# A mixer's meta strips turned in one transposition, and another order of steps at the begin of the inverse

## What was changed

Four strips of 16 columns are copied or scaled by GpSimd into one tile `metas` (at columns 0, 32, 64, 96): k, v of the attention, and the two strips of p, which GpSimd multiplies by the reciprocal of the row sum in VectorE's place. One transposition of that tile, in "turn p", takes the place of four; the ones in "turn" and "turn v" go. ScalarE's copies of the turned strips all move behind it, into "f pt". GpSimd issues the row DMA of the next head after the strips. The wait for p's turned strips now frees `fv`, too.

In TensorE's list "turn" moves from 84 to 85. In VectorE's list "qk" moves behind "level 0", "fox bias" from 72 to 107, ahead of "level 1", "silu z" from 76 to 121, behind "mask 4", and "y lo" from 72 to 110 of the next head; for the last head it stays.

```diff
+        META_AT = {"k": 0, "fv": 32, "fox0": 64, "fox1": 96}
+        metas = mt("metas", [P, P])
...
-            (28, "columns"), (80, "k sum"), (84, "turn"), (87, "qk"), (88, "kk"), (96, "fq sum"), (97, "transpose"),
+            (28, "columns"), (80, "k sum"), (85, "turn"), (87, "qk"), (88, "kk"), (96, "fq sum"), (97, "transpose"),
...
-            (68, "silu", "k"), (71, "unit k"), (72, "g diff"), (72, "fox bias"), (76, "silu", "z"), (84, "decay b"),
-            (86, "b mat"), (92, "qk"), (96, "level", 0), (98, "mask", 1), (99, "q dec"), (103, "unit fq"),
-            (105, "unit fk"), (108, "level", 1), (112, "inverse turned", 1), ...
+            (68, "silu", "k"), (71, "unit k"), (72, "g diff"), (84, "decay b"),
+            (86, "b mat"), (96, "level", 0), (96, "qk"), (98, "mask", 1), (99, "q dec"), (103, "unit fq"),
+            (105, "unit fk"), (107, "fox bias"), (108, "level", 1), (112, "inverse turned", 1), ...
-            ... (120, "mask", 4), (127, "level", 4), (127, "meta", 0),
+            ... (120, "mask", 4), (121, "silu", "z"), (127, "level", 4), (127, "meta", 0),
-            (182, "y"), (184, "y lo"))
+            (182, "y"), (184, "last y lo"), (222, "y lo"))
...
+            def k_meta(n):
+                if n > 1:
+                    gp.wait_ge(sem("fox p turned"), n - 1)
+                else:
+                    gp.wait_ge(sem("cleared"), 19)
+                gp.wait_ge(sem("unit k"), n)
+                gp.tensor_copy(metas[:, 0:META], kT[:, 0:META]).then_inc(sem("meta copied"), 1)
+
+            def fox_metas(n):
+                b, turn = head_tile("fv", n)
+                gp.wait_ge(tile_free[b], turn + 2)
+                at_ = META_AT["fv"]
+                gp.tensor_copy(metas[:, at_:at_ + META], fv[:, 0:META]).then_inc(sem("meta copied"), 1)
+                gp.wait_ge(sem("row inv"), n)
+                for t in range(2):
+                    at_ = META_AT[f"fox{t}"]
+                    gp.tensor_scalar(metas[:, at_:at_ + META], f_p[:, F_AT[t]:F_AT[t] + META], f_inv[:, t:t + 1], None,
+                                     ALU.mult).then_inc(sem("meta copied"), 1)
...
             for n in range(1, HEADS + 1):
+                k_meta(n)
                 meta_coefficients(n)
+                gp.wait_ge(sem("meta coef"), 32 * n)
+                fox_metas(n)
                 if n < HEADS:
                     head_rows(n + 1)
-                gp.wait_ge(sem("meta coef"), 32 * n)
... (pe_turn)
-                for c, (t0, w) in enumerate(CHUNKS[:2]):
-                    mm = pe.transpose(bank[3][0:w, 0:P] if c else bank[3][0:w, 2 * P:3 * P], kT[:, t0:t0 + w], ident)
-                mm.then_inc(sem("k turned"), 1)
+                t0, w = MAIN[0]
+                pe.transpose(bank[3][0:w, 0:P], kT[:, t0:t0 + w], ident).then_inc(sem("k turned"), 1)
... (pe_turn_v)
-                for c, (t0, w) in enumerate(CHUNKS):
-                    o = bank[3][0:w, (c - 1) * P:c * P] if c else bank[3][0:w, 2 * P:3 * P]
-                    mm = pe.transpose(o, fv[:, t0:t0 + w], ident)
+                for c, (t0, w) in enumerate(MAIN):
+                    mm = pe.transpose(bank[3][0:w, c * P:(c + 1) * P], fv[:, t0:t0 + w], ident)
... (pe_turn_p)
-                pe.transpose(bank[4][0:META, 0:P], f_p[:, 0:META], ident)
-                pe.transpose(bank[4][0:META, P:2 * P], f_p[:, F_AT[1]:F_AT[1] + META],
-                             ident).then_inc(sem("fox p turned"), 1)
+                pe.wait_ge(sem("meta copied"), 4 * n)
+                pe.transpose(bank[4][:, 0:P], metas[:, :], ident).then_inc(sem("fox p turned"), 1)
... (act_turned)
-                act.activation(k_dec_m[0:META, :], bank[3][0:META, 2 * P:3 * P], ACT.Copy,
-                               scale=to_last[0:META, 0:1]).then_inc(sem("k dec"), 1)
... (act_f_v)
-                act.activation(f_v_m[0:META, :], bank[3][0:META, 2 * P:3 * P], ACT.Copy).then_inc(sem("fox v"), 1)
... (act_f_pt)
-                act.activation(f_pt_m[0:META, :], bank[4][0:META, 0:SEQ], ACT.Copy).then_inc(sem("fox pt"), 1)
+                turned = {x: bank[4][a:a + META, 0:P] for x, a in META_AT.items()}
+                for t in range(2):
+                    act.activation(f_pt_m[0:META, t * P:(t + 1) * P], turned[f"fox{t}"],
+                                   ACT.Copy).then_inc(sem("fox pt"), 1)
+                act.activation(f_v_m[0:META, :], turned["fv"], ACT.Copy).then_inc(sem("fox v"), 1)
+                act.wait_ge(sem("cols"), 6 * n)
+                act.activation(k_dec_m[0:META, :], turned["k"], ACT.Copy,
+                               scale=to_last[0:META, 0:1]).then_inc(sem("k dec"), 1)
... (dve, before the first head: `metas` joins the tiles that are cleared; dve_soft)
-                    o = f_p[:, F_AT[t]:F_AT[t] + FW[t]]
+                    o = f_p[:, F_AT[t] + META:F_AT[t] + FW[t]]
```

## What the kernel has to compute

```
gated delta rule:  q,k = l2norm(silu(conv(.))), v = silu(conv(.)), chunks of the sequence
    a = strictly lower part of (k beta) k^T * decay;  w = (a + 1)^-1 [v beta, k beta e^g]
    v_new = w_val - w_key S;  o = (q e^g) S + (q k^T * decay) v_new
    S = S e^g_last + (k e^(g_last - g))^T v_new;  y_a = rms_norm(o) * silu(z)
forgetting attention:  q,k = rms_norm(.), c = cumsum(log_sigmoid(f))
    p = softmax(q k^T / sqrt(128) + c_i - c_j, causal);  y_b = p v
mix = sigmoid(gate_a) * (y_a W_a) + sigmoid(gate_b) * (y_b W_b);  h = h + mix W_out
```

## The kernel as it stood

| what | value |
|---|---|
| median of 3 runs | 2766.52 us (2764.97 to 2766.84) |
| the profiled execution | 2765.66 us, span 2763.9 us |
| granted TensorE clock | 0.999 of full speed |
| busy share of the span | PE 99%, PEld 89%, DVE 73%, ACT 51%, POOL 10% |
| chain that ended last | PE 95%, DVE 2%, ACT 1%, issue 1% |

### Profiler output for the unedited kernel

The page is one execution under the profiler, slowest core; times in us unless marked ns, Lnnn a source line. Parts: engine busy times, 40 slices in busy tenths (PEclk is TensorE's granted clock), DMA queues, the critical chain, the costliest instruction groups (busy, mean ns, idle before and its releaser), DMA issues.

```text
span 2763.9 us, 50784 instructions
## 1 busy us (share of the span) xinstructions
PE 2731.6 (99%) x17645; PEld 2460.9 (89%) x17645; DVE 2016.8 (73%) x3665; ACT 1408.5 (51%) x2437; POOL 289.8 (10%) x259
## 2 busy tenths in 40 slices
PE   7999999999999999999999999999999999999998
PEld 7999999999999888888888888888888998888887
DVE  7887888788788666567765665756777777788876
ACT  6556655655565443444443443534545555445553
POOL 0000000000000000004700000000370001500014
PEclk9999999999999999999999999999999999999999
DMA  6444444444444555556555555555555444544445
GB/s 218 151 154 139 155 140 158 138 148 152 146 149 137 183 182 190 189 184 220 176 197 188 184 192 183 193 194 182 196 179 175 165 168 160 184 166 143 145 156 182
DMA packets 130235, 472.74 MB, mean 171 GB/s; under 512 B 15136, under 2 KB 15136, under 8 KB 129952
## 3 DMA queue, kind: packets, MB, share of 16 engines
q1 hardware_dynamic: 126144, 457.37, 49.1%
q0 software_dynamic: 3936, 13.34, 1.6%
HBM read 468.40 MB, written 2.25 MB: 170 GB/s over the span
## 4 chain that ended last, share of the span: by engine, by line
PE 95%; DVE 2%; ACT 1%; issue 1%; DMA 0%; DVEq 0%; ACTq 0%; SPq 0%
PE bank L317 41%; PE bank L318 21%; PE bank L319 7%; PE bank L321 7%; PE bank L320 7%; PE bank L818 1%; PE bank L864 1%; PE bank L873 1%; DVE w_lo L293 1%; PE bank L1088 1%; PE bank L1248 0%; PE bank L930 0%; PE bank L1165 0%; ACT w_hi L287 0%; PE bank L1264 0%
## 5 line engine op out<-in xcount | busy, mean ns | idle before, releaser
L293 DVE TENSOR_TENSOR w_lo<-raw,w_hi 128x1024 fp32r<-128x1024 f32 x862 | 1058.1, 1252 | 136.6 <-ACT w_hi L287 132.5
L287 ACT ACTIVATE w_hi<-raw 128x1024 fp32r<-128x1024 f32 x862 | 896.1, 1052 | 433.6 <-PE bank L318 421.6
L317 PE MATMUL bank<-ya,w_hi 128*128 128x512 f32 x1792 | 625.3, 393 | 0.7 <-DVE h L2209 0.7
L317 PE MATMUL bank<-ux,w_hi 128*128 128x512 f32 x1744 | 621.1, 398 | 0.1
L318 PE MATMUL bank<-ya,w_lo 128*128 128x256 f32 x1792 | 500.9, 279 | 0.0
L318 PE MATMUL bank<-ux,w_lo 128*128 128x256 f32 x1744 | 487.6, 280 | 0.0
L319 PE MATMUL bank<-u,w_hi 128*128 128x272 f32 (+1 forms) x1296 | 409.8, 316 | 5.6 <-DVE u L444 3.7
L317 PEld LDWEIGHTS bank<-ya,w_hi 128*128 128x128 f32 x1792 | 336.6, 188 | 77.3 <-issue 2.2
L317 PEld LDWEIGHTS bank<-ux,w_hi 128*128 128x128 f32 x1744 | 327.6, 188 | 74.1 <-issue 2.9
L321 PE MATMUL bank<-u,w_lo 128*128 128x272 f32 (+1 forms) x1296 | 372.7, 288 | 0.0
L320 PE MATMUL bank<-u,w_hi 128*128 128x272 f32 (+1 forms) x1296 | 372.3, 287 | 0.0
(11 more groups left out here) (411 smaller groups left out, 3799.6 us busy)
## 6 DMA issues: line engine op xcount, KB each, us to landing
raw<-in_stream SPq DMA_DIRECT2D x864, 512.0 KB, 3.4
mix_row<-rows POOLq DMA_DIRECT2D x16, 408.0 KB, 4.5
xT<-in_xT SPq DMA_DIRECT2D x4, 544.0 KB, 5.5
mix_coef_m<-meta_rows POOLq DMA_DIRECT2D x16, 128.0 KB, 4.2
h<-in_xT POOLq DMA_DIRECT2D x1, 2048.0 KB, 9.5
out_dram<-h SPq DMA_DIRECT2D x8, 256.0 KB, 2.4
consts<-in_consts POOLq DMA_DIRECT2D x1, 1817.0 KB, 9.5
meta_rows<-mix_b_mat POOLq DMA_DIRECT2D x16, 1.0 KB, 2.9
```

The costliest lines, as they stand in the source:

```text
L287: act.activation(w_hi[:, slot], raw[:, slot], ACT.Copy).then_inc(hi_ready, 1)
L293: dve.tensor_tensor(w_lo[:, slot], raw[:, slot], w_hi[:, slot].bitcast(F32), ALU.subtract).then_inc(lo_ready, 1)
L317: pe.matmul(o, a, x, start=first, stop=False)
```

## On the chip

New time over old: 1.0026, so close to no change.

The changed kernel takes **2773.39 us** (median of 10 runs, 2773.09 to 2773.67) against 2766.07 us for the kernel before in the same job: ratio 1.0026, 95% interval 1.0018 to 1.0035. The profiled execution has a span of 2771.6 us, 7.7 us more than before, at the same granted clock of 0.999.

The account below looks back on a forecast made before the run. TensorE, busy 99%, was taken as the bound, with VectorE and ScalarE queues full in one stretch. Per head 0.41 - 0.11 + 0.13 = 0.43 us later, 6.9 us over 16 heads: 2773.4 us, own range 2768 to 2778, chance 0.66.

Parts of the forecast that it names:

- Strips: TensorE drops three transpositions per head (k, v, p), 0.11 us each, 0.33 us per head if nothing else moves.
- The turn of k: TensorE's turn one product later: its 0.29 us stall goes, the second is nearly gone; head gains some 0.5 us up to there.
- ScalarE holds VectorE: VectorE's split behind the normalised k waits for ScalarE's high half: about 1 us idle, everything behind only 0.22 us earlier.
- Level 1: Fox bias ahead of level 1 adds 0.70 us; its last step ends at 342.77, not 342.29; second product 0.41 us behind.
- Silu of z: Ahead of level 4 on VectorE it adds 0.33 us; fifth product loses 0.24 us, less 0.11 for p's strip: 0.13.
- GpSimd: Its new strip steps take about 0.2 us each and fit in the 1.3 us before the joint transposition; no wait.
- the first: Rival: both stalls go and no new one comes, level 1 ends before 342.0; 0.77 us per head gained, 2754 us; chance 0.14.
- The second: Rival: the stalls only move, only k's strip stays; 0.1 us per head, 2765 us; chance 0.13.
- The third: Rival: GpSimd's scaled strips of p come late behind VectorE's split; 1.65 us per head, 2793 us; chance 0.07.
- the rule that the prediction names: A two-input VectorE step in SBUF and a GpSimd step reading SBUF share a port; the second waits for all the first.

Follow-up runs that it names:

- Experiment 5: The changed kernel with ScalarE's high part of the previous head's y moved from place 185 to 218, behind the root of fk: 2768.45 us.
- experiment 2: The kernel before with only the fox bias moved in VectorE's list, from 72 to 107: 2776.51 us.
- experiment 7: The kernel before with the change's three lists (order of steps) but its own four transpositions, without the strips' joint one: 2777.73 us.
- experiment 1: The changed kernel with the fox bias alone back at its old place 72 in VectorE's list: 2762.36 us, 0.9985 of the kernel before.
- experiment 4: The changed kernel with VectorE's decayed q moved from ahead of level 1 to behind level 2, the fox bias left where it was: 2767.56 us.

## Afterwards

### Why the prediction was right

Step by step, per head, from the same head in both traces. The rows of TensorE that the last terms rest on, first of the kernel before, then of the kernel after:

```profile
349.79 0.27 PE L884 MATMUL bank<-consts,mix_inv 128*128 128x128 f32 x1
...
350.67 0.49 PE L873 MATMUL bank<-mix_prod,mix_part 128*128 128x128 f32 x2
...
352.83 0.60 PE L955 MATMUL bank<-mix_f_pt_m,mix_f_v_m 128*128 128x256 f32 x2
```

```profile
352.90 0.28 PE L908 MATMUL bank<-consts,mix_inv 128*128 128x128 f32 x1
...
356.10 0.60 PE L979 MATMUL bank<-mix_f_pt_m,mix_f_v_m 128*128 128x256 f32 x2
```

- *Strips.* v's place gave 0.09 us of its 0.11: from the matmul behind the second product to the turn of the inverse ahead of the turn of p are 7.06 us (345.84 to 352.90), where it was 7.15 (342.64 to 349.79). p's gave nothing, though I took 0.11 us off the loss at level 4 for it: step 4 starts 0.88 us behind that turn in both kernels (350.67 and 353.78), 0.05 to 0.06 us behind the end of its mask on VectorE, which hangs on that turn and not on the strips. The term is mis-sized by 0.11 us, and I had not looked at what the step right behind the strips waits for.
- *The turn of k.* No wait is left. The first product came 0.52 us earlier; I had said 0.5. No run moves the turn alone. The reading that two places wait in every head left out a third, k's sum of squares (3.1 us in 16 times), which stayed as it was.
- *ScalarE holds VectorE.* The split started 0.21 us earlier, forecast 0.22, with 1.06 us of idling that ScalarE ends. Experiment 5 shows that it is ScalarE and not the split's place: 0.31 us less ahead of it is 0.31 us of time. But there is a second such split, behind level 0, and I had not seen it, though the trace of before shows it without a bracket: at 337.99 us it starts 0.10 us after the step ahead of it has ended, and ScalarE's high half ends at 337.89, too. With the bias alone moved it gives all of the 0.22 us back (experiment 2). In the kernel after it starts 0.26 us earlier, and 0.18 of these come with the strips, which take a step off ScalarE (experiment 7). I had set that step of ScalarE aside as too late to matter. So this step came out right for half of a reason, and the rest was luck.
- *Level 1.* Its last step ends 0.42 us later, forecast 0.48; in the order alone it is 0.61 later (experiment 7). The loss at the second product is 0.37 us, forecast 0.41. TensorE waits one instruction sooner than I named, at the turn of the inverse, which reads level 1's first step; the product then waits a second time. Experiments 1, 2 and 4 show that this term is VectorE's queue ahead of level 1.
- *Silu of z.* From the turn of the inverse ahead of the turn of p, the fifth product starts 0.05 us later (355.77, 2.87 us after 352.90; 2.82 before), and the matmul behind it comes 0.33 us after it instead of 0.22: 0.16 us. I had 0.24 us for this, less the 0.11 of p's strip. Taking it back gave 0.16 us a head.
- *GpSimd.* TensorE waits for it nowhere in the mixer, and without its new steps, in the order alone, the time is longer and not shorter. The scaled strips began as the reciprocal ended and were done 0.44 us ahead of the transposition (353.56):

```profile
352.40 0.72 POOL L774 TENSOR_SCALAR mix_metas<-mix_f_p,mix_f_inv 128x16 f32<-128x16 f32 x2 [4.80 <-DVE mix_f_inv L2083]
```

The sum by these rows is 0.37 - 0.09 + 0.16 = 0.44 us, 7.0 us in 16 heads, where I had 0.43 and 6.9; 7.3 were measured. The heads' distance agrees: from the first one's normalised k to the last one's are 808.71 us before (59.27 to 867.98) and 815.26 after (59.73 to 875.00), 0.44 us more for each of the 15. The time came out right with one term of it wrong: p's 0.11 us are missing, and the terms at the second and the fifth product, where I had counted on it, came out smaller (0.37 for 0.41 and 0.16 for 0.24) and made up for it: that the sum fits to 0.01 us is luck. The range of 0.1 to 0.7 us a head doesn't follow from the bounds given for its terms either: with all of them at their best the head gains 0.5 us.

Of the rivals, the first needed level 1 in time; experiments 1, 4 and 5 bring it forward in three ways, and the time falls by 11.0, 5.8 and 4.9 us. The second needed level 1 to end 0.4 us earlier than I had added up, and it ended 0.06 us earlier. The third did not come, as the strips had 0.44 us to spare.

### What to carry to other kernels

Where two or three queues run full side by side, an instruction taken off one is worth what the next wait behind it leaves over, so follow the step right behind it before it is counted. Move a step behind the consumer that sets the pace, not just out of a stretch that looks crowded: that stretch may have had slack that another queue imposed. And test an edit that brought nothing once more when the wait behind it is gone.

### What the runs showed of the hardware

A small GpSimd step costs as much as I took or twice that, and not always the same. The grouped rows of GpSimd in the kernel after (count, then busy us and mean ns):

```profile
L774 POOL TENSOR_SCALAR mix_metas<-mix_f_p,mix_f_inv 128x16 f32<-128x16 f32 x32 | 11.6, 434 | 76.9 <-DVE mix_f_inv L2083 76.9
...
L763 POOL COPY mix_metas<-mix_kT 128x16 f32<-128x16 f32 x16 | 5.5, 345 | 456.7 <-DVE mix_kT L1900 456.7
...
L770 POOL COPY mix_metas<-mix_fv 128x16 f32<-128x16 f32 x16 | 3.1, 196 | 106.3 <-ACT mix_fv L1524 106.3
```

Two copies of one shape take 0.345 and 0.196 us; the slow one (332.00 to 332.34 us in the head shown) runs beside VectorE's differences of g, and beside the fast one (347.40 to 347.60) VectorE's own step took 0.33 us where the like one takes 0.29:

```profile
347.42 0.33 DVE L1991 TENSOR_TENSOR mix_part<-mix_inv,consts 128x128 f32<-128x128 f32 x1
```

So the two hold each other up here as in the earlier trace rows, but by little: had VectorE's step waited for all of the copy, as in the rule that the prediction names, it would have ended at 347.89 us, and it ended at 347.75. GpSimd's spans are rough, and how much of the 0.15 us between the copies is VectorE's doing, no run here tells apart.

A product that has waited cost more here than its wait. The matmul behind it came 0.25 us after the second product and 0.33 us after the fifth, against 0.14 and 0.22 where it had not waited, so 0.11 us each time, as much as a whole transposition; I had taken 0.08 from the one example in the earlier trace rows.
